# Filter stage of a hybrid Hyena and attention step: modulation and sums of squares as matmuls, tap sums and differences out of the tap matmul

## What was changed

The weights of the last filter matmul are summed and subtracted first (GpSimd, two operations a unit), so that the two matmul groups of a channel tile give the sum and the difference of the taps, and the decay multiply writes `both` at once. The first tap of either stream is put right by a small matmul (`first`) and a copy. Magnitudes: ScalarE takes absolute values of sum and difference, VectorE the larger of the two with an accumulated sum. The sums of squares and the modulation become small matmuls, and the modulation weights are laid out by tiles. The order of loads and the order of work in the opening change with it. Cut to its core:

```diff
-        taps = ph.sb("taps", [P, 2, 2, NT])
+        xb = ph.sb("xb", [P, 4, NT])
...
# sync
                 def load_ada(i):
-                    if i >= 3:
-                        sp.wait_ge(S["ada"], 2 * (i - 2))
-                    sp.dma_start(araw[:, i % 3], A["w_ada_first"][i]).then_inc(s_ain[i % 3], 16)
+                    if i >= 2:
+                        sp.wait_ge(S["ada"], i - 1)
+                    sp.dma_start(adaw[:, i % 2], A["w_ada_first"][i]).then_inc(s_ain[i % 2], 16)
...
+                sp.dma_start(condc[:], A["cond_cols"]).then_inc(S["ccol"], 16)
+                load_ada(0)
+                for k in range(3):
+                    load_x(k)
+                load_w3(0)
+                load_ada(1)
+                for k in range(3, 6):
+                    load_x(k)
                 sp.dma_start(condb, A["cond"].to_broadcast([P, 2, D_MODEL])).then_inc(S["cond"], 16)
-                for i in range(2):
-                    load_ada(i)
-                for k in range(6):
-                    load_x(k)
-                load_ada(2)
-                load_w3(0)
                 for u in range(2):
                     load_decay(u)
-                sp.dma_start(sgn[:], A["sgn"]).then_inc(S["in"], 16)
-                sp.dma_start(dp[:], A["dft_prompt_taps"]).then_inc(S["in"], 16)
-                for m in range(2):
-                    load_matrix(m)
-                sp.wait_ge(S["scond"], 1)
-                sp.dma_start(cond_kept, condb).then_inc(S["cst"], 16)
                 for k in range(6, KD):
                     load_x(k)
-                for i in range(3, 5):
-                    load_ada(i)
 
                 sp.wait_ge(S["hi"], 1)
                 sp.wait_ge(S["lo"], 1)
...
+                sp.dma_start(sgn[:], A["sgn"]).then_inc(S["in"], 16)
+                sp.dma_start(dp[:], A["dft_prompt_taps"]).then_inc(S["in"], 16)
+                for m in range(2):
+                    load_matrix(m)
+                sp.wait_ge(S["scond"], 1)
+                sp.dma_start(cond_kept, condb).then_inc(S["cst"], 16)
-                for i in range(5, 9):
+                for i in range(2, 9):
                     load_ada(i)
# tensor
+                def squares_sum(k):
+                    pe.wait_ge(S["xsq"], k + 1)
+                    for i in range(NT // P):
+                        last = pe.matmul(ps[:, 5, i:i + 1], xs[k][:, i * P:(i + 1) * P], ones[:, 0:1],
+                                         start=(k == 0 and i == 0), stop=(k == KD - 1), skip_group_check=True)
+                    last.then_inc(S["xmm"], 1)
+
+                def modulation(i):
+                    if i == 0:
+                        pe.wait_ge(S["scol"], 1)
+                    pe.wait_ge(s_ain[i % 2], 16 * (i // 2) + 16)
+                    for k in range(KD):
+                        last = pe.matmul(ps[:, 0, 2 * i:2 * i + 2], adaw[:, i % 2, k, :], condc[:, k, :], start=(k == 0),
+                                         stop=(k == KD - 1))
+                    last.then_inc(S["ada"], 1)
...
+                            pe.wait_ge(S["fix"], CT * n)
+                        else:
+                            pe.wait_ge(S["ssm"], 1)
+                        for c in range(CT):
+                            for i, x in enumerate(hid[n // 2]):
+                                last = pe.matmul(first[:, 2 * c:2 * c + 2], w3s[:, 1, c, :], x[:, 0:TS + 1:TS],
+                                                 start=(i == 0), stop=(i == 1))
+                        last.then_inc(S["f0"], 1)
...
-                            last = pe.matmul(pre[:, c, :], w3s[:, ct, d, :], x[:, c * CH:(c + 1) * CH],
+                            last = pe.matmul(pre[:, c, :], w3s[:, 2 * d, ct, :], x[:, c * CH:(c + 1) * CH],
...
+                network(0)
+                for k in range(2):
+                    squares_sum(k)
+                network(1)
+                for k in range(2, KD):
+                    squares_sum(k)
+                    if k < 5:
+                        modulation(k - 2)
                 pe.wait_ge(S["dup"], 96)
                 for ct in range(CT):
                     for d in range(2):
                         hidden_to_taps(0, ct, d)
-                for ct in range(CT):
-                    for f in (0, 2, 4):
-                        turn(0, ct, f)
+                        modulation(3 + 2 * ct + d)
+                    if ct:
+                        for f in (0, 2, 4):
+                            turn(0, ct - 1, f)
+                for i in range(11, NA):
+                    modulation(i)
+                for f in (0, 2, 4):
+                    turn(0, CT - 1, f)
# vector
-                    dve.tensor_tensor(taps[:, u % 2, d, :].rearrange("p (c n) -> p c n", c=3), pre,
+                    dve.tensor_tensor(both[:, ct, d, :].rearrange("p (c n) -> p c n", c=3), pre,
                                       decay[:, u % 2, :].rearrange("p (c n) -> p c n", c=3), ALU.mult
                                       ).then_inc(S["taps"], 1)
+                    if d == 1:
+                        dve.wait_ge(S["taps"], 2 * u + 2)
+                        dve.wait_ge(S["f0"], n + 1)
+                        dve.tensor_copy(both[:, ct, :, 0:TS + 1:TS],
+                                        first[:, 2 * ct:2 * ct + 2].unsqueeze(1).to_broadcast([P, 2, 2])
+                                        ).then_inc(S["fix"], 1)
...
+                def magnitude(n, ct):
+                    u = n * CT + ct
+                    dve.wait_ge(S["abs"], u + 1)
...
+                        dve.scalar_tensor_tensor(out=a[:, cols], in0=a[:, cols], scalar=1.0, in1=b[:, cols], op0=ALU.mult,
+                                                 op1=ALU.max, accum_out=l1[:, n % 2, ct, st:st + 1]).then_inc(S["l1"], 1)
...
                 for ct in range(CT):
                     for d in range(2):
                         decayed(0, ct, d)
-                        modulation(6 + 2 * ct + d)
...
+                    if ct:
+                        for f in (0, 2, 4):
+                            low_part(0, ct - 1, f)
                     for f in (0, 2):
                         folds(0, ct, f)
...
+                    magnitude(0, ct)
...
+                            if s in (5, 7, 9, 11):
+                                magnitude(n + 1, (s - 5) // 2)
# gpsimd: both_of and the adds of xs[k] are gone
+                for n in range(NU):
+                    pool.wait_ge(S["w3"], 32 * (n + 1))
...
+                    pool.tensor_tensor(w3c[:], w3[:, 0], w3[:, 1], ALU.add).then_inc(S["w3c"], 1)
+                    pool.wait_ge(S["w3c"], 2 * n + 1)
+                    pool.tensor_tensor(w3[:, 1], w3[:, 0], w3[:, 1], ALU.subtract).then_inc(S["w3c"], 1)
# scalar: absolute
-                        nc.scalar.activation(junk[:, :, 0:cols.stop - cols.start], taps[:, u % 2, :, cols], ACT.Abs,
-                                             accum_out=l1[:, n % 2, ct, st:st + 1]).then_inc(S["l1"], 1)
+                    nc.scalar.activation(xb[:, 2 * (u % 2):2 * (u % 2) + 2], both[:, ct], ACT.Abs).then_inc(S["abs"], 1)
```

More of the change, by code:

```diff
@@ L281, in filters @@
         spare = fold[:].rearrange("p a n -> p (a n)")[:, 0:NT]
-        xs = (both[:, 2, 1], taps[:, 0, 0], taps[:, 0, 1], taps[:, 1, 0], taps[:, 1, 1], spare, taps[:, 0, 0], taps[:, 0, 1])
+        bufs = (both[:, 2, 1], xb[:, 0], xb[:, 1], xb[:, 2], xb[:, 3], spare)
+        xs = bufs + bufs[1:3]
         condb = both[:, 3, :, 0:D_MODEL]
-        once = [araw[:].rearrange("p a n -> p (a n)")[:, 3 * BR + i * (FOLD + 1):3 * BR + (i + 1) * (FOLD + 1)] for i in range(2)]
-        waste = hout[:].rearrange("p a n -> p (a n)")
+        adaw = araw[:].rearrange("p b (k m) -> p b k m", m=P)
+        first = ps[:, 5, 16:16 + 2 * CT]
         z, ang, cyc, h1, h2 = (both[0:HY_EMB, 0, 0], both[:, 0, 1], both[:, 1, 0], both[:, 1, 1], both[:, 2, 0])
@@ L465, in _, with network @@
             def _(pe):
[L466 to L476, removed]
+                def network(i):
+                    if i == 0:
+                        pe.wait_ge(S["net"], 112)
+                    else:
+                        pe.wait_ge(S["sin"], 1)
+                    w, x = (xp[0:HY_EMB, 0, 0:DEPTH * HY_FFN], z) if i == 0 else (xp[:, 1, 0:DEPTH * HY_FFN], h1)
+                    for c in range(3):
+                        last = pe.matmul(pre[:, c, :], w, x[:, c * CH:(c + 1) * CH], start=True, stop=True)
+                    last.then_inc(S["pre"], 1)
+                def squares_sum(k):
[5 more added lines that the diff above has]
+                def modulation(i):
+                    if i == 0:
+                        pe.wait_ge(S["scol"], 1)
[4 more added lines that the diff above has]
+                    last.then_inc(S["ada"], 1)
                 def hidden_to_taps(n, ct, d):
@@ new lines, in magnitude @@
+                def magnitude(n, ct):
+                    u = n * CT + ct
+                    dve.wait_ge(S["abs"], u + 1)
```

(38 more changed lines are left out.)

126 lines of the change are left out of this document (51 added, 75 removed).

## The computation

```python
def hyena_filter_spectrum(L, p):
    ...                                   # z: position features, 33 of them
    h = jnp.sin(fq[0] * (z @ w1 + b1))
    h = jnp.sin(fq[1] * (h @ w2 + b2))
    h = (h @ p['hy_f_w3']).reshape(L, 2, HY_ORDER, D_HY)
    h = h * jnp.exp(-t * deltas)[:, None, None, :]
    h_f, h_b = h[:, 0], h[:, 1]
    h_full = jnp.concatenate([h_f, zeros((1, HY_ORDER, D_HY)), h_b[1:][::-1]], axis=0)
    h_full = h_full / (jnp.sum(jnp.abs(h_full), axis=0, keepdims=True) + NORM_EPS)
    return jnp.fft.rfft(h_full, axis=0)

def trunk_layer(x, cond, ...):
    mod = jax.nn.silu(cond) @ p['w_ada'] + p['b_ada']
    shift, scale, gate = jnp.split(mod[:, None, :], 3, axis=-1)
    h = rms_norm(x, p['norm_g']) * (1.0 + scale) + shift
    ...
```

## The kernel as it stood

| | |
|---|---|
| time, median of 3 runs | 3632.62 us (3628.2 to 3634.34) |
| span of the profiled execution | 3625.7 us |
| busy: PE, PEld | 3282.8 us (91%), 3057.4 us (84%) |
| busy: DVE, ACT, POOL | 1843.0 us (51%), 1082.4 us (30%), 791.9 us (22%) |
| first ten of 40 equal slices, PE busy, tenths | 2 5 8 8 8 9 9 8 9 9 |
| first ten slices, DVE busy, tenths | 7 7 6 7 3 4 2 4 4 4 |
| first ten slices, PEclk, tenths of full speed | 6 6 8 8 9 9 9 9 9 9 |

### One profiled run, no edit

The page is one execution under the profiler, slowest core; times in us unless marked ns, Lnnn a source line. Parts: engine busy times, 40 slices in busy tenths (PEclk is TensorE's granted clock), DMA queues, the critical chain, the costliest instruction groups (busy, mean ns, idle before and its releaser), DMA issues. The chain is left out here.

```text
span 3625.7 us, 48034 instructions
## 1 busy us (share of the span) xinstructions
PE 3282.8 (91%) x18198; PEld 3057.4 (84%) x18198; DVE 1843.0 (51%) x2355; ACT 1082.4 (30%) x1714; POOL 791.9 (22%) x393
## 2 busy tenths in 40 slices
PE   2588899899999999988999899999999999889999
PEld 1366699889889999966899797988989999867999
DVE  7767342444544573268552332544543762288451
ACT  2244342434434112122211332444442112122221
POOL 3223121221221111122122231122121211122123
PEclk6688999999999999999999899999999999999999
DMA  6466634324422443366544523342423433466534
GB/s 207 151 206 195 213 131 130 117 89 122 129 87 91 153 159 133 127 227 212 181 161 145 179 100 116 117 125 92 122 93 117 156 138 139 146 224 203 178 134 171
DMA packets 222805, 536.29 MB, mean 148 GB/s; under 512 B 37748, under 2 KB 95861, under 8 KB 221206
## 3 DMA queue, kind: packets, MB, share of 16 engines
q1 hardware_dynamic: 215670, 507.95, 41.9%
q10 hardware_dynamic: 6912, 25.17, 2.6%
HBM read 397.80 MB, written 162.28 MB: 154 GB/s over the span
## 5 line engine op out<-in xcount | busy, mean ns | idle before, releaser
L2156 PE MATMUL ps<-hh,w_high 128*128 128x384 f32 x1152 | 409.3, 355 | 5.5 <-ACT attn_fout L2307 4.4
L2156 PE MATMUL ps<-hh,w_low 128*128 128x384 f32 x1152 | 390.0, 339 | 0.0
L2156 PE MATMUL ps<-hl,w_high 128*128 128x384 f32 x1152 | 388.4, 337 | 0.0
L1377 PE MATMUL ps<-hh,w_high 128*128 128x384 f32 x1344 | 310.5, 338 | 7.2 <-PEq L116 7.2
L1377 PE MATMUL ps<-hl,w_high 128*128 128x384 f32 x1344 | 306.2, 335 | 0.0
L1377 PE MATMUL ps<-hh,w_low 128*128 128x384 f32 x1344 | 306.0, 335 | 0.0
L2486 DVE TENSOR_TENSOR attn_wl<-ps,attn_wh 128x512 fp32r<-128x512 f32 (+2 forms) x200 | 117.4, 587 | 291.3 <-ACT attn_wh L2343 291.3
L2466 DVE TENSOR_REDUCE attn_nmax<-ps 128x1 f32<-128x1280 f32 x144 | 195.3, 1356 | 135.7 <-PE ps L2179 135.6
L1377 PEld LDWEIGHTS ps<-hh,w_high 128*128 128x128 f32 x1344 | 239.9, 188 | 11.7 <-POOLq L1476 7.8
L2333 ACT ACTIVATE low<-ps,attn_nmax 128x1280 f32<-128x1280 f32 x144 | 176.7, 1227 | 231.1 <-DVE attn_nmax L2466 231.1
L1377 PEld LDWEIGHTS ps<-hl,w_high 128*128 128x128 f32 x1344 | 240.7, 189 | 0.0
(11 more groups left out here) (301 smaller groups left out, 7284.6 us busy)
## 6 DMA issues: line engine op xcount, KB each, us to landing
tables<-in_dft_conv SPq DMA_DIRECT2D x64, 512.0 KB, 4.2
gates<-attn_fout SPq DMA_DIRECT2D x144, 192.0 KB, 3.2
branch_gate<-gates SPq DMA_DIRECT2D x48, 576.0 KB, 4.0
w_raw<-in_w_mg ACTq DMA_DIRECT2D x48, 512.0 KB, 4.0
mixin_grow<-in_w_ada SPq DMA_DIRECT2D x48, 512.0 KB, 3.6
conv_dh<-tables SPq DMA_DIRECT2D x96, 256.0 KB, 2.9
conv_dl<-tables SPq DMA_DIRECT2D x96, 256.0 KB, 3.5
aux<-qk SPq DMA_DIRECT2D x64, 288.0 KB, 6.3
```

The lines of the kernel that those rows point to most:

```text
L1377: last = pe.matmul(dst, w[:, b, k, :], x[:, k, cols], start=(k == 0 and n == 0), stop=(k == KD - 1 and n == 2))
L2156: last = pe.matmul(ps[:, X_BANK, 0:CH], w[:, j % 2, k, :], x[:, k, (c % 3) * CH:(c % 3 + 1) * CH], start=(k == 0 and n == 0), stop=(k == K ...
```

## On the chip

Run time went up by 1.1%.

The changed kernel takes 3672.21 us (median of 4 runs, 3660.59 to 3676.22) against 3633.48 us (4 runs, 3628.2 to 3634.38): ratio 1.0111, 95% interval 1.0098 to 1.0124, so 39 us slower. All eight runs are in the faster of the two states that a kernel can run in. Its profiled execution ran 3672.62 us with a span of 3671.0 us, 45.3 us above the span before.

The account below looks back on a forecast made before the run. It took the opening as bound by VectorE and the four units by TensorE's waits for taps from GpSimd's adds; -24 us in the units and +10 in the opening gave -14 us: 3,619 us, range 3,598 to 3,642.

Parts of the forecast that it names:

- 24 us gained in the four units: Filter units: 20 us credited from TensorE's 27.6 us of tap waits, plus 4 us for a clock that dips less.
- 10 us lost in the opening: Before the first spectrum: last products and transposes end near 147 us, against 137 before the change.
- nothing behind the filter stage: The change was said to act in about the first 440 us; the sum has no term for later code.
- the first tap matmul at 78 us: Opening: taps stand behind sums of squares and the third product's late weight load; first tap matmul 63 us before, about 78 after.
- four tiles at 15 us: Opening, from the first tap matmul on: 4 tiles at some 15 us each.
- five modulation products and the last transposes: End of the opening: these end near 147 us; modulation products were put at about 3.6 us each.
- The prediction's way to the other side: Half clock: tiles 19 us, last products 18 more, opening ends near 165; VectorE eats half the units' gain; 3,648 us; slower 0.17.
- The third product's weights: Opening: this load stands behind the hidden-vector copies on SyncE's queue, holding three sums of squares and then the taps.
- 20 of them were credited: Units: of 27.6 us of TensorE tap waits after 140 us, 20 gained, as GpSimd's adds go but VectorE gets magnitudes.
- 4 us for a steadier clock: Units: 4 us gained for a clock that dips less, with PEclk at 8 to 9 in those slices.
- 1.7 were forecast: Units: VectorE's added magnitude pass takes about 1.7 us a tile, at the pace of its other passes.

## Review

### Why the prediction was wrong

Forecast were 3,619 us, 14 us faster; measured were 3672.21 us, 39 us slower. The sum had 24 us gained in the four units, 10 us lost in the opening, and nothing behind the filter stage. All three terms failed: the units gained nothing (some 25 us missing, the largest error), the opening lost 18.7 us (9 missing), and the code behind the filters, which the change does not touch, took 18.1 us more. Means over all profiles that bear on each term give +1.2, +21.0 and +17.3 us, 39.5 us together, so these three are the whole of it.

**Behind the filters: not in the sum at all.** The prediction gave this part no term and no reason for none. The change lengthens TensorE's stream by 414 matmuls and as many weight loads, and so moves every later instruction. In attention TensorE goes round a loop, once a head. In the kernel before, blocks of instructions are loaded in that loop (27 from 783 to 1190 us); TensorE stops some 1.5 us at its return, and 1.1 us more ahead of the score matmuls, for GpSimd's low part of the keys. In the changed kernel none are loaded there; TensorE does not stop at the return, comes to the scores sooner and stands 2.7 us for GpSimd. The stops' sum over six heads is nearly the same (16.3 us against 15.3), but behind the long one the clock is at its lower level for some 3 us, and the same 17024 matmuls are busy 13.4 us longer. Over seventeen profiles TensorE was at the lower level for 150 to 169 us of this part with short stops, and for 178 to 209 us with long ones; the means are 34 us apart. Half of that, as an estimate of what the lower of two levels costs, is 17 us, and the part's mean times differ by 17.3.

That it is the place and not the data was shown from both sides: 15 useless one-column matmuls, added to the kernel before, made it 0.40% slower (0.27 to 0.52%), and the changed kernel without 24 small matmuls, whose units were no shorter than those of its like, took 3651.56 us, 0.66% above the kernel before and not 1.11%. Filling an idle gap of the changed kernel with 49 useless matmuls gave 0.64%. At like places the change costs 0.64 to 0.71% (1.0111 divided by 1.0040), 23 to 26 us; the rest is the place. No row of the profile before could price this. The Trainium skill, page "Runtime: NRT & Kernel Launch", section "Instruction fetch mechanics", says that each engine's instructions are fetched in blocks of 256, that a taken branch out of the two blocks held stalls the engine, and that TensorE's instruction memory has room for 2,048. The traces agree with the stall where blocks are loaded: there TensorE stops 1.0 to 2.9 us at the loop's return. They do not agree with two blocks as all that is held: nine profiles go round the loop, which takes some nine blocks a head where it is loaded, without loading one. Why the loop stays held at some places and not at others, no run here shows.

**The opening: the step that failed is the clock of the last products.** The prediction had the first tap matmul at 78 us (it came at 78.07) and four tiles at 15 us (their first matmuls came 10.7, 14.5 and 15.6 us apart, and the fourth ended at 134.5). Then it let five modulation products and the last transposes end within 9 us, at 147 us, though at its own 3.6 us a product the five alone make 18. They took 19 us, from 134.5 to 153.4, and the transposes ended near 157. (The same transposes before the change ended at 141.1 us, not at the 137 from which the loss was counted.) Windows of the changed kernel show the clock (us; busy of PE, PEld, DVE, ACT, POOL with instructions; granted clock, DMA share, GB/s):

```profile
60.00:75.00 15.00, 14.14 (x67) 14.15 (x67) 0.00 (x0) 0.00 (x0) 0.00 (x0) 0.50 0.22 76
...
120.00:135.00 15.00, 12.72 (x56) 12.26 (x55) 8.61 (x17) 3.54 (x4) 0.00 (x0) 0.50 0.26 76
```

TensorE is busy 85 to 97% of the time from 60 to 150 us, with passes of one, two and 128 columns and a few of 384, and the granted clock stays at 0.50, the lower of its levels (1.2 of 2.4 GHz). A one-column pass takes 0.222 us there (18 in 3.98 us) and 0.114 us at 27 us, at full clock. The Trainium skill, page "TensorE: Matmul & The Clock Gate", Part 1, has the throttled state as the default, which activity releases; here it was not released in these 90 us. With the operands turned round, so that 512 columns of weights pass by, a product took 1.88 us where the thin passes took 3.57, the granted clock over the same 90 us was 0.84, and ScalarE's first copy of a spectrum, the mark of the opening's end, came at 142.9 us, against 153.9 with thin passes and loads as early. The prediction's way to the other side, at 3,648 us, had the clock at half throughout: the tiles did not take its 19 us, the last products took its 18 (its own terms, 78 and 4 times 19 and 18, make 172 us and not the 165 it names). The main sum priced the earlier products at half clock and the last five, without a row for it, at no more than half of that.

**The queue was read right.** The third product's weights stood behind the hidden-vector copies on SyncE's queue, as said; TensorE stood for them for 16.54 us. With those loads asked for earlier, the same mark came at 153.9 us and not 168.9 (150.2 before the change). So 15 of the 18.7 us hang on the order of the loads, a cost that the sum had inside its 78 us. With seven of eight passes of each product left out, but the loads late, it came at 157.8 us, 11 us sooner: the two costs overlap.

**The units: a wait's length was taken for a gain.** 27.6 us of TensorE's time were waits for taps; 20 of them were credited, and 4 us for a steadier clock. The waits for taps fell by 8.8 us, to 18.1 us (means of eleven profiles with this code and three with the code before), and other waits took their place: those for low parts rose from 1.9 to 7.8 us, those for summed weights from 0.2 to 4.3 us. In all TensorE stood 48 to 61 us in the units, and 49 to 54 us before. VectorE stayed as full as it was. Its groups in the units, kernel before and then after:

```profile
L647 DVE TENSOR_TENSOR fspec_fold<-fspec_araw 128x256 f32<-128x256 f32 x48 | 38.9, 850 | 0.4
```

```profile
L701 DVE TENSOR_TENSOR fspec_fold<-fspec_once 128x256 f32<-128x256 f32 x48 | 18.2, 420 | 0.4
...
L669 DVE SCALAR_TENSOR_TENSOR fspec_xb<-fspec_xb 128x1024 f32<-128x1024 f32 x12 | 14.7, 1224 | 0.0
...
L669 DVE SCALAR_TENSOR_TENSOR fspec_xb<-fspec_xb 128x128 f32<-128x128 f32 x12 | 3.5, 292 | 0.4
```

Of the 48 short folds before, nine took 2.6 to 2.9 us, each until 0.28 us after one of GpSimd's adds had ended, and the others 0.42 us. With those adds gone all take 0.42 us, 20.7 us less in sum; the magnitude pass takes 18.2 us of it back (1.5 us a tile; 1.7 were forecast), and VectorE is busy 162.2 us against 165.5. With that pass cut to 8 columns the units took 286.4 us, against a mean of 292.8 in eleven profiles with it and 291.6 in three of the units before: so it costs about 6 us, of which the 20 credited for 27.6 had allowed for some; with it cut, the waits for low parts are 2.7 us. Neither the 24 first-tap matmuls (292.7 us without) nor earlier weights (291.0) showed a cost beyond the spread of 290 to 300. The clock did not steady either: 0.88 to 0.92 in the units against 0.90. Why 18 us of waits for taps stayed, with GpSimd out of the way, is open: that VectorE, which ends them, has as much to do as before suggests it, but with its magnitude pass cut they were still 16.4 us.

**What it could have been.** With the operands turned, so that 512 columns of weights pass by, the loads asked for earlier, the big copy cut in eight and ten pads for the place, the kernel took 3616.59 us (3609.15 to 3624.17) against 3630.89: ratio 0.9959, 0.9947 to 0.9971. The same idea made the kernel 1.1% slower or 0.4% faster.

### What to carry to other kernels

Price a run of narrow matmuls at the pass time of the stretch into which they go, however busy they keep TensorE, and let the long side of the operands be the one that moves. A wait that ends on one engine is a gain only up to the next wait behind it: credit it after looking which comes next, and what work the waited-for engine receives in return. When two versions differ by under 1%, pad either with a few useless instructions and look whether the unchanged part of the program keeps its time, before the difference is put down to the change.

### What the hardware showed that was not expected

Fifteen useless matmuls cost 15 us, not by their own time. They moved the attention loop to a place where it goes round without loading an instruction; TensorE, no longer held up at the loop's return, then stood for GpSimd 2.7 us in one piece where it had stood twice for less, and paid for that in clock. Being early at a wait was the slower way. A VectorE fold of 0.42 us, started beside one of GpSimd's 3 us adds, took until 0.28 us after the add's end in all ten cases of the trace. Another point is on reading: with early loads the profile writes a granted clock of 1.00 from the start, while 142 matmul records take 30 us, 0.21 us each, and its timeline has 16 two-column passes in 3.55 us, the pass time of the lower level. A window of that kernel (columns as above):

```profile
30.00:60.00 30.00, 30.00 (x142) 30.00 (x142) 9.34 (x10) 9.80 (x9) 0.00 (x0) 1.00 0.59 163
```

Ahead of the first change that a trace records, the duration of a known pass is the better witness. Last, in the kernel with turned operands TensorE stood 7.7 us for the low part of a matrix, whose load was asked for behind one 4.7 MB copy; with that copy cut in eight between other loads the first spectrum came 9.4 us sooner (135.7 for 145.1).
